# Weight sums moved from GpSimd into VectorE's convolution taps, and four experts of layer 0 used ahead of the second tile's norm

### What is the reference?

```python
hn = rms_norm(h, g_mix_pre); proj = hn @ w_in               # 1024 -> 2*1024 + 2*1024 + 1024 + 3*1024
z_sgu, z_conv, z_pool, z_gate = split(proj)
br_a = spatial_gating(gelu(z_sgu)) @ w_sgu_out              # layer norm of half the values, mixing of tokens
br_b = silu(layer_norm(conv31(a * sigmoid(gate)))) @ w_conv_out   # depthwise, 31 taps
br_c = multiscale_pool(z_pool) @ w_pool_out
gates = sigmoid(z_gate)                                     # three gates of 1024
merged = gates[0] * br_a + gates[1] * br_b + gates[2] * br_c
h = h + rms_norm(merged @ w_out, g_mix_post)
...                                                         # dense FFN, per-layer embedding
for layer in range(2):
    h = layer_norm(alpha * h + mixer(h))
    for each head of 8:                                     # product keys: 16 experts of 16384 per token and head
        e, gate = top16(query(h), keys)
        y += gate * gelu(u[e] . h) * v[e]
    h = layer_norm(alpha * h + y)
```

### Which lines change?

The sums of unit 0 are formed by VectorE. The last two passes of the taps are taken out of their loop; in the last one a sum is formed ahead of taps 8, 16 and 24, and the fourth after the taps. GpSimd splits the inputs earlier, into another place of memory, and splits the pool's output only after four steps. The norms of the values move two units further back. Of the last branch's merge VectorE takes three parts of four, not two.

In layer 0 the projection of the second tile takes its remaining products in another order, and rows 7, 0 and 1 are given up one at a time as their last product ends; row 6 waits for the whole. The first four experts have their dot products, weights and matmuls ahead of the second tile's norm (in both layers), and the pieces of the search that stood among them move to the experts after.

```diff
+FIRST = 4
-        SPLIT_X, SPLIT_P = region(17, 4 * STEPS, P), region(95, 4 * STEPS, P)
+        SPLIT_X, SPLIT_C, SPLIT_P = (region(at, 4 * STEPS, P) for at in (63, 17, 95))
-        def row(s):
-            return (s + 2) % RING
+        def row(layer, s):
+            return s if layer else (2, 3, 4, 5, 7, 0, 1, 6)[s]
@@ TensorE, seven_step
-                        if unit:
-                            pe.wait_ge(combined, step - STEPS + 1)
-                        else:
-                            pe.wait_ge(combined_pool, step + 1)
+                        pe.wait_ge(combined, step + 1)
@@ TensorE, merged
+            pe.wait_ge(part_merged, 5)
             for c in range(2):
-                pe.wait_ge(part_merged, 4 + c + 1)
-                pe.wait_ge(merged_dve, c + 1)
+                pe.wait_ge(merged_dve, 2 * c + 1)
@@ TensorE, peer
-                        if q % 4 == 3 and 0 <= q < 15:
+                        if kt == 16 and (c, k) in ((1, 15), (0, 3), (0, 7)):
+                            last.then_inc(rows_left, 1)
+                        elif not rest:
+                            last.then_inc(projected, 1)
+                        elif q % 4 == 3 and 0 <= q < 15:
                             last.then_inc(w_free[(base + q // 4) % SLOTS], 1)
-                        if not rest:
-                            last.then_inc(projected, 1)
...
+                if kt == 16:
+                    last.then_inc(w_free[(base + 1) % SLOTS], 1)
+                for s in range(FIRST):
+                    weigh_slot(layer, 0, s, layer * (PEER_SLOTS + 1) + 1 + s + 1)
                 pe.wait_ge(third_loaded, 16 * (layer + 1))
@@ TensorE, experts
-                    for s in range(TOPK):
+                    for s in range(0 if u else FIRST, TOPK):
...
             peer(0, YG, 16, out0, [(1, 0), (1, 1)],
-                 [(1, k) for k in range(2, 8)] + [(0, k) for k in range(8)] + [(1, k) for k in range(8, 16)])
+                 [(1, k) for k in range(8, 16)] + [(0, k) for k in range(8)] + [(1, k) for k in range(2, 8)])
@@ GpSimd
+            pool.wait_ge(input_ready, 2)
+            for j in range(STEPS):
+                split(X1, SPLIT_X, j)
+            pool.wait_ge(split_pool, STEPS)
             pool.wait_ge(sgu_w_loaded, 16)
...
-            pool.wait_ge(input_ready, 2)
-            for j in range(STEPS):
-                split(X1, SPLIT_X, j)
-
-            for j in range(STEPS):
-                b, _, w = SEVEN_UNITS[0]
-                b += j
-                pool.wait_ge(w_full[b % SLOTS], 16 * (b // SLOTS + 1))
-                if j >= 2:
-                    pool.wait_ge(steps_done, j - 1)
-                x = WR[:, b % SLOTS, :, :].rearrange("p a b -> p (a b)")
-                t13, t1, _, t2, t4 = seven_sums(0, j)
-                link(nc.gpsimd.tensor_tensor(t13, x[:, w:3 * w], x[:, 0:2 * w], ALU.subtract))
-                link(nc.gpsimd.tensor_tensor(t2, x[:, 2 * w:3 * w], t1, ALU.subtract))
-                nc.gpsimd.tensor_tensor(t4, x[:, 3 * w:4 * w], t2, ALU.subtract).then_inc(combined_pool, 1)
...
+            pool.wait_ge(steps_done, STEPS)
             for j in range(STEPS):
                 split(POOLMIX, SPLIT_P, j)
-            pool.wait_ge(steps_done, SEVEN_STEP0[BRANCH])
             for j in range(STEPS):
                 if j % 2 == 0:
                     pool.wait_ge(input_ready_act, j // 2 + 1)
-                split(CV, SPLIT_X, j)
+                split(CV, SPLIT_C, j)
...
-            for part in PARTS[:2]:
-                merge(2, *part)
+            merge(2, *PARTS[0])
@@ GpSimd, gathers
-                            if par == 0 and s == RING // 2:
-
+                            if par == 0 and layer == 0 and 4 <= s < RING - 1:
+                                pool.wait_ge(rows_left, s - 3)
+                            if par == 0 and s == RING - 1:
                                 pool.wait_ge(projected, TT * (layer + 1))
@@ ScalarE, peer
                 exps(0, units0 + 1, None)
+                for s in range(FIRST):
+                    slot_weights(0, s, None)
                 root(RT)
@@ VectorE
+            def taps(j, between={}):
                 for k in range(CONV):
+                    if k in between:
+                        chain.wait_back(0)
+                        combine(0, between[k])
                     for c in range(2):
...
-            with repeat(dve, 2, (chain, 2 * CONV)) as i:
-                taps(i * 2 + 4)
+            taps(4)
+            taps(6, {8: 0, 16: 1, 24: 2})
+            combine(0, 3)
...
-            norm_values(0)
             combine(1, 0)
...
-            norm_values(1)
+            norm_values(0)
             combine(2, 0)
...
-            for j in range(1, STEPS):
-                combine(BRANCH, j)
+            combine(BRANCH, 1)
+            norm_values(1)
+            combine(BRANCH, 2)
+            combine(BRANCH, 3)
...
-            for i, (tt, c, _) in enumerate(PARTS[2:]):
+            for tt, c, there in ((1, 0, 3), (1, 1, 2), (0, 1, 4)):
@@ VectorE, peer
+                for s in range(FIRST):
+                    slot_dots(0, 0, s, None)
                 mixer_norm(1)
                 dve.wait_ge(tokens_ready, 4 * layer + 4)
-                with repeat(dve, HEADS // 2, (chain, 2 * PIECE_STEPS)) as i:
-                    for unit in range(2):
+                pieces = [(p, 1) for p in range(CARRIED, PIECES)] + [(p, 2) for p in range(CARRIED)]
+                for s in range(FIRST, TOPK):
+                    slot_dots(0, 0, s, None)
+                    for p, unit in pieces[2 * (s - FIRST):][:2] if s < 2 * FIRST else pieces[s:s + 1]:
+                        if (p, unit) == (0, 2):
+                            dve.wait_ge(head_scored, scored + 2)
+                        piece(p, unit, None)
+                unit_dots(0, 1, None)
+                with repeat(dve, HEADS // 2 - 1, (chain, 2 * PIECE_STEPS)) as i:
+                    for unit in (2, 3):
                         unit_dots(0, unit, i)
```

More of the change, by code:

```diff
@@ L379, in build @@
         first_copied = sem("first_copied")
-        combined_pool, split_pool, gated = sem("combined_pool"), sem("split_pool"), sem("gated")
+        split_pool, gated = sem("split_pool"), sem("gated")
         mix_read, part_merged, merged_dve = sem("mix_read"), sem("part_merged"), sem("merged_dve")
@@ L409, in build @@
         waits_passed = sem("waits_passed")
+        rows_left = sem("rows_left")
         keys_loaded = sem("keys_loaded")
@@ L708, in _ @@
             for j in range(STEPS):
-                seven_step(BRANCH + 1, j, CV, SPLIT_X, convolved, None, None, (lambda k: pe.wait_ge(mix_read, k + 2)))
+                seven_step(BRANCH + 1, j, CV, SPLIT_C, convolved, None, None, (lambda k: pe.wait_ge(mix_read, k + 2)))
             for j in range(STEPS):
@@ L958, in peer @@
                 for c in range(2):
-                    nc.tensor.matmul(AUX[c][:, :], ALPHA_I[:, :], HTM[:, 0, c * 512:(c + 1) * 512], start=True, stop=False)
+                    last = nc.tensor.matmul(AUX[c][:, :], ALPHA_I[:, :], HTM[:, 0, c * 512:(c + 1) * 512], start=True, stop=False)
+                if kt == 16:
+                    last.then_inc(w_free[(base + 1) % SLOTS], 1)
+                for s in range(FIRST):
+                    weigh_slot(layer, 0, s, layer * (PEER_SLOTS + 1) + 1 + s + 1)
                 pe.wait_ge(third_loaded, 16 * (layer + 1))
@@ L971, in peer, with weigh_slot @@
                 ring.wait_stored(uses + 12)
-            def weigh_slot(tt, s, count, closes=False):
+            def weigh_slot(layer, tt, s, count, closes=False):
                 pe.wait_ge(diag_ready, count)
@@ L978, in weigh_slot @@
                     last = nc.tensor.matmul(AUX[2 * tt + c][:, :], DG[:, slot, :],
-                                            G[:, row(slot), D + c * 512:D + (c + 1) * 512], start=False, stop=closes)
+                                            G[:, row(layer, slot), D + c * 512:D + (c + 1) * 512], start=False, stop=closes)
                 last.then_inc(slot_free, 1)
@@ L996, in experts @@
                 for u in range(HEADS):
-                    for s in range(TOPK):
-                        weigh_slot(0, s, base + u * TOPK + s + 1, u == HEADS - 1 and s == TOPK - 1)
+                    for s in range(0 if u else FIRST, TOPK):
+                        weigh_slot(layer, 0, s, base + u * TOPK + s + 1, u == HEADS - 1 and s == TOPK - 1)
                         if 1 <= u <= HEADS - AHEAD and s == 2:
@@ L1003, in experts @@
                         if u < HEADS - AHEAD:
-                            for k in range(3) if u and s == 2 else () if u and s < 2 else (s,):
+                            two = 2 * (s - FIRST)
+                            for k in range(3) if u and s == 2 else () if u and s < 2 else \
+                                    (two, two + 1) if u == 0 and s < 2 * FIRST else (s,):
                                 query_step(k)
@@ L1019, in experts @@
```

(61 more changed lines are left out.)

### Where does the old version spend its time?

The page is one execution under the profiler, slowest core; times in us unless marked ns, Lnnn a source line. Parts: engine busy times, 40 slices in busy tenths (PEclk is TensorE's granted clock), DMA queues, the critical chain, the costliest instruction groups (busy, mean ns, idle before and its releaser), DMA issues.

```text
span 2302.3 us, 21846 instructions
## 1 busy us (share of the span) xinstructions
PE 2074.8 (90%) x6098; PEld 1096.2 (48%) x6098; DVE 1433.8 (62%) x3220; ACT 697.5 (30%) x1511; POOL 725.1 (31%) x641
## 2 busy tenths in 40 slices
PE   9989999999999999999887787889999989777876
PEld 8854455454876655444332222367544534222222
DVE  3997757675363336666666666532666666666664
ACT  1112102110200214334443434424334344343442
POOL 0274340000000004445544444400244544444442
PEclk9999999999999999999999999999999999999999
DMA  5434443444445249999999999973699999999997
GB/s 227 146 128 166 163 156 132 174 169 167 182 151 222 85 156 388 422 421 421 422 421 422 422 422 422 421 289 103 257 421 422 421 421 422 421 422 422 422 422 323
DMA packets 98441, 703.05 MB, mean 305 GB/s; under 512 B 11136, under 2 KB 11648, under 8 KB 13248
## 3 DMA queue, kind: packets, MB, share of 16 engines
q0 software_dynamic: 73856, 537.17, 56.2%
q1 hardware_dynamic: 20880, 147.33, 17.6%
q10 hardware_dynamic: 3632, 17.63, 2.1%
HBM read 700.51 MB, written 1.05 MB: 305 GB/s over the span
## 4 chain that ended last, share of the span: by engine, by line
PE 42%; DMA 30%; ACT 5%; issue 5%; DVE 3%; POOL 1%; POOLq 0%; DVEq 0%; ACTq 0%
DMA arena<-uv,expert_index 30%; PE aux L978 12%; PE acc L556 10%; PE acc L521 6%; PE aux L521 4%; PE aux L831 4%; PE acc L901 2%; PE acc L988 1%; ACT arena L1511 1%; ACT arena L1514 1%; ACT L1511 1%; POOL arena L1247 1%; ACT L1503 1%; DVE arena L2220 1%; PE acc L878 0%
## 5 line engine op out<-in xcount | busy, mean ns | idle before, releaser
L978 PE MATMUL aux<-arena 128*128 128x512 f32 x2048 | 1006.1, 620 | 186.0 <-ACT arena L1514 181.7
L1247 POOL DMA_INDIRECT arena<-uv,expert_index x512 | 589.2, 1151 | 1000.1 <-PE aux L978 612.2
L2220 DVE SCALAR_TENSOR_TENSOR arena<-arena 128x1024 f32<-128x1024 f32 x512 | 634.1, 1239 | 425.5 <-DMA arena<-uv,expert_index 424.9
L978 PEld LDWEIGHTS aux<-arena 128*128 128x128 f32 x2048 | 366.3, 192 | 725.5 <-ACT arena L1514 438.8
L1511 ACT ACTIVATE arena<-ident,dots 128x128 f32<-128x128 f32 x512 | 205.2, 401 | 702.8 <-DVE arena L2220 700.3
L556 PE MATMUL acc<-x,w_ring 128*128 128x256 f32 x1264 | 277.4, 382 | 5.1 <-DVEq L1957 2.7
L556 PEld LDWEIGHTS acc<-x,w_ring 128*128 128x128 f32 x1264 | 241.8, 192 | 39.6 <-issue 3.4
L1514 ACT ACTIVATE arena<-arena,gate 128x128 f32<-128x128 f32 x512 | 205.5, 401 | 17.0
L1743 DVE TENSOR_TENSOR first_query_weights<-w_ring 128x1024 f32<-128x1024 f32 (+1 forms) x63 | 76.1, 1207 | 106.3 <-PE aux L521 102.2
L521 PE MATMUL acc<-first_query_weights,arena 128*128 128x512 f32 (+1 forms) x268 | 133.4, 580 | 0.0
L1719 DVE SCALAR_TENSOR_TENSOR arena<-arena,channel_vectors x240 | 115.4, 562 | 0.2
(11 more groups left out here) (328 smaller groups left out, 1846.5 us busy)
## 6 DMA issues: line engine op xcount, KB each, us to landing
w_ring<-stream SPq DMA_DIRECT2D x139, 1024.0 KB, 4.8
arena<-uv,expert_index POOLq DMA_INDIRECT x512, 14.8
first_query_weights<-first_heads ACTq DMA_DIRECT2D x4, 1024.0 KB, 8.5
row_vectors<-rows ACTq DMA_DIRECT2D x3, 1024.0 KB, 12.4
scratch<-keys ACTq DMA_DIRECT2D x2, 1024.0 KB, 6.3
arena<-ret_out_held ACTq DMA_DIRECT2D x2, 1024.0 KB, 15.4
x<-first_heads ACTq DMA_DIRECT2D x2, 1024.0 KB, 4.8
arena<-rows ACTq DMA_DIRECT2D x1, 1024.0 KB, 4.7
```

Source lines behind the costliest of these rows:

```text
L978: last = nc.tensor.matmul(AUX[2 * tt + c][:, :], DG[:, slot, :], G[:, row(slot), D + c * 512:D + (c + 1) * 512], start=False, stop=closes)
L1247: pool.indirect_dma_start(G[:, row(s), :], None, uv, bass.IndirectOffsetOnAxis(ap=EIDX[:, par, s:s + 1], axis=0),).then_inc(gathered[s % R ...
L2220: v.scalar_tensor_tensor(G[:, row(slot), 0:D], G[:, row(slot), 0:D], 1.0, HTM[:, tt, :], ALU.mult, ALU.mult, accum_out=HD[:, slot:slot + 1 ...
```

### How fast was the old version?

| | |
|---|---|
| median of 3 runs | 2305.41 us (2303.39 to 2305.59) |
| profiled execution, its span | 2303.99 us, 2302.3 us |
| TensorE busy | 2074.8 us, 90% |
| VectorE busy | 1433.8 us, 62% |
| GpSimd busy | 725.1 us, 31% |
| ScalarE busy | 697.5 us, 30% |
| chain that ended last | TensorE 42%, DMA 30%, ScalarE 5%, issue 5%, VectorE 3% |
| gathers (L1247) | 512, 537.17 MB with their queue, 56.2% of the 16 DMA engines' span |
| one sum of 1024 columns on VectorE (L1743) | 1207 ns mean |
| dot product of one slot on VectorE (L2220) | 1239 ns mean |

### Faster or slower?

The kernel now needs 0.59% less time.

The changed kernel takes 2292.02 us (median of 4 runs, 2289.9 to 2292.83) against 2305.5 us of the kernel before in the same comparison: ratio 0.9941, 95% interval 0.9926 to 0.9957, so 13.5 us less, and by the interval between 9.9 and 17.1 us (2305.5 x 0.0043 and x 0.0074). The profiled execution has a span of 2290.6 us, before 2302.3. Predicted were 2288 us, with 2282 to 2296 as the range. Single executions are shifted against each other from their first microseconds on: in the seven profiles of this document the pool's products, ahead of the first matmul of the gates, end between 160.2 and 163.8 us.

What follows compares the result with a forecast made beforehand. TensorE, waiting for GpSimd's sums of weights, was taken to bound 150 to 200 us, and the gathers layer 0. The terms 15.0 - 1 + 3.5 = 17.5 us gave 2288 us, 8 in 10 between 2282 and 2296.

Steps and rivals of the forecast that it cites:

- the sums of the first gate: Around 150 to 200 us: VectorE forms them between taps, TensorE goes on at 162 us at full clock, 15.0 us.
- 12.8 us of waiting: After 161.9 us: TensorE's wait for the first sums of weights from GpSimd, to be removed, 12.8 us.
- 2.2 us of low clock: First matmuls after that idle time: granted clock 0.89 over 20 us, about 2.2 us to be regained.
- sums that come late: First gate: some of VectorE's sums come a little late for TensorE, 1 us taken off the gain.
- 3.5 us for layer 0: Layer 0's gathers: low-rate gaps close with rows given up singly and four experts used early, 3.5 us with smaller gaps.
- the early rows and experts: Layer 0: they keep the gather queue holding work from 854 us on, the source of the 3.5 us.
- Its rival: VectorE lags about 1 us per gate and branch step, gathers wait for indices: about 2313 us; slower 0.02.

### Why was the prediction nearly right in the total and wrong in one term?

**The main cause is the sums of the first gate, and it was foreseen.** With them on VectorE (and the splits, norms and merges that go with it), and the expert stages left as before, the kernel took 2290.35 us against 2305.21: 14.9 us, all of the measured gain (13.5 us with both parts). Before, TensorE had nothing to do from 161.9 to 174.75 us, 12.8 us, as GpSimd's first subtraction took 23.69 us beside VectorE's taps. It was contention and not GpSimd's own speed: the same operation of the kernel before, when the taps were over, took a tenth of that (timeline of the kernel before):

```profile
183.45 2.35 POOL L1185 TENSOR_TENSOR first_query_weights<-w_ring 128x1024 f32<-128x1024 f32 x1 [2.33 <-PE acc L521]
```

The Trainium skill, "SBUF — State Buffer", section "Who interferes with whom", says that a VectorE instruction with two inputs in SBUF contends with a GpSimd instruction that reads SBUF. The taps have two such inputs, and the trace agrees: 23.69 us beside them, 2.35 us after them.

It is not always GpSimd that waits. In the same kernel, from 100 to 125 us, GpSimd's additions for the pool took 1.1 to 1.3 us each beside the pass of 60 taps before, and that pass took 43.68 us in place of 23.84. In the changed kernel the first of these additions took 22.96 us, and the 60 taps 23.83 us. The runs don't show what decides which engine waits.

**The size of that term.** The prediction put it at 12.8 us of waiting and 2.2 us of low clock, less 1 us for sums that come late, 14.0 us. From the end of the pool's products (161.9 us in the first profile of either kernel) to the last transposes of the merged branches it is 169.8 us before and 154.2 us after, 15.6 us less (15.3 in the second pair of profiles). 15.4 us of it are there when the second unit begins, before the moved norms and merges come: so it is the sums. Late sums cost next to nothing: the deduction of 1 us was not needed.

**The step that failed: 3.5 us for layer 0, from gaps in the gathers.** The step read windows in which the DMA engines moved 265 and 321 GB/s instead of 421 and took the difference as time of the stage. The gaps are closed after the change, and the stage is no shorter: 658.0 us on average of three profiles in the old order, 658.3 us of three in the new. Two things are behind it.

The Trainium skill, "DMA: Bandwidth & Descriptors", section "Why a DMA increments its semaphore by 16 and not by 1", says that a DMA runs on up to 16 engines that finish independently, and that each of them counts once towards its completion. The trace agrees: it has sixteen increments for every gather. For the last gather of layer 0 they come, counted from the issue of the first gather (us):

| | mean of the 16 | 15th | last |
|---|---|---|---|
| before, two profiles | 655.2, 655.4 | 656.2, 656.9 | 657.7, 658.5 |
| expert stages as before, sums on VectorE | 655.2 | 656.3 | 657.7 |
| changed, two profiles | 653.5, 653.2 | 654.7, 654.6 | 658.6, 658.4 |
| changed, layer 1 alone as before | 653.5 | 654.7 | 657.7 |
| changed, products with the first weight block first again | 653.1 | 654.9 | 656.1 |

First, for the mean engine the early rows and experts are worth 1.9 us, not 3.5. They close the gaps that the prediction read, but they open another: the four rows that are used early are soon full again, and the thirteenth gather waits over 10 us for TensorE to free the fifth row. In the changed kernel this hole is filled by a block of weights, 1.05 MB. The new order of the projection gives back the first block of the weight ring some 18 us later (counted from the first gather), because the tiles that it holds now come last; the block that takes its place was loaded ahead of the first gather before, and is loaded beside the gathers after: 4.19 MB of weights in the stage became 5.24 MB. With that block's products put first again the hole is open, 364 GB/s over 20 us, and the mean engine ends at 653.1 us, within 0.4 us of the changed kernel. The diff showed the new order, and the prediction looked at the rows of the ring that it frees and not at the weights that it holds, nor at the row that comes after the four.

Second, the stage ends with the last engine and not with the mean. Before, the last of the sixteen ends 1.4 to 1.6 us after the fifteenth, in the changed order 3.0 to 4.0 us after it, and this takes back the 1.9 us. Windows of the changed kernel, at the end of the layer:

```profile
1490.00:1491.00 1.00, 0.92 (x2) 0.49 (x3) 0.00 (x0) 0.03 (x1) 0.00 (x0) 1.00 0.41 172
...
1493.00:1494.00 1.00, 0.53 (x1) 0.30 (x2) 0.21 (x1) 0.40 (x1) 0.00 (x0) 1.00 0.06 25
1494.00:1495.00 1.00, 1.00 (x4) 0.38 (x2) 1.00 (x2) 0.00 (x0) 0.00 (x0) 1.00 0.06 25
```

A share of 0.06 is one engine of sixteen, still at work on gathers that the others have done. With the first block's products put first again the last engine ended 1.2 us after the fifteenth, and so the stage took 656.1 us, 2.2 us less than 658.3. That is one profile, and why an engine falls back stays open. In the first profile of the changed kernel it does so in steps: five times it loses 0.9 us to the mean, each time about 2 us after an 8 KB packet of the instruction queue q14 (at 91, 152, 359, 410 and 652 us after the first gather). With the first block's products first the packets come at the same points, but only the last of these steps shows. This is read from traces and was not tried.

**What the prediction left out.** It took the early experts as a matter of layer 0; they are in both layers. In layer 1 they cost 1.7 us: 657.8 us on average of three profiles against 656.1 of four without them, and with layer 1 alone put back in the changed kernel the stage took 655.9 us. The gathers had no gap there to close. The thirteenth gather waits 10.48 us there too, and from 40 to 60 us into the stage the rate falls to 392 to 416 GB/s, where without the early experts it is 419 to 424. The mean engine ends 1.1 us later with them (654.1 against 652.9 us); the rest is the last engine. That the wait for the fifth row is the reason was not tried by itself.

It also counted nothing for the clock outside the gates. After 2.7 us of idle time before the retention's projections TensorE is granted full clock in both profiles of the kernel before and 0.83 over 10 us in all five profiles of kernels with the sums on VectorE, which costs 1.5 us. Why the same idle time is answered differently stays open.

Together: 15.6 us from the gates, 1.5 us lost to the clock, 0.3 us in layer 0 and 1.7 us in layer 1 make 12.1 us, beside 11.9 us between the mean spans of two profiles each (2303.1 and 2291.25 us) and 13.5 us between the medians. The prediction's sum was 17.5 us. That the time lies in its range is in part luck: the gates brought 1.6 us more than the 14.0 counted, and this hid some of what the expert stages and the clock did not bring. Its rival, that VectorE falls behind TensorE and that gathers wait for indices, did not occur: from 195 us on TensorE has hardly a pause in the gates and branches, and only the first gather of each layer waits for an index.

### What carries over to other kernels?

Read from the profile what an engine does with the same operation beside a busy neighbour and without one: here a helper that ran ten times slower than alone held TensorE for 12.8 us, far more than the gaps in the transfers were worth. A low mean rate of the DMA engines is time only for the engine that ends last. And when an order of work is changed to free one buffer early, list all other buffers that the old order freed, see what their next loads will run beside, and ask which wait comes next when the first one is gone.

### What did the runs show of the hardware?

A GpSimd subtraction of 128 x 1024 took 23.69 us beside VectorE's taps and 2.35 us without them; beside an earlier pass of the same 60 taps GpSimd's additions went on at 1.1 to 1.3 us each, and the pass took 43.68 us in place of 23.84. VectorE's halves of a branch's merge took 1.60 to 1.64 us beside GpSimd's and 0.68 to 0.69 us without. Gathers of 1.05 MB kept 421 to 422 GB/s for hundreds of microseconds. Of the sixteen increments of such a gather the first and the last came 0.3 us apart at the start of the changed kernel's layer 0 and 6.9 us apart at its end, where the last three gathers landed 2.5 us apart while the mean share of the engines was already 0.14 or less. The granted clock after an idle time of 2.7 us was 1.00 in two of two profiles and 0.83 in five of five, by kernel, with the same section of the program before it.
